# A decoder layer's token mixer: where Cnorm and the layernorm stand in the interleaved streams

### What does this kernel compute?

```python
h = _layernorm(ALPHA * h + _parallel_mixer(h, ...), ln2_g, ln2_b)

def _parallel_mixer(h, w_in, lb, gnorm, pool_w, pool_scale, w_out):
    q, f, i, g, v = jnp.split(h @ w_in, [512, 1024, 1536, 2048], axis=-1)
    q = silu(q); forget = lb + (1 - lb) * sigmoid(f); key = 1 - forget
    o = _hgrn2_chunk_scan(heads(q), heads(key), heads(i), heads(log(forget)))  # chunks of 64, a state of 128x128 for each of 4 heads
    o = o * rsqrt(mean(o * o, -1) + RMS_EPS) * gnorm
    o = o.reshape(b_, s_, 512) * silu(g)
    p = _causal_multiscale_pool(v, pool_w, pool_scale)      # windows 2, 4, 8, 16
    return concatenate([o, p], -1) @ w_out
```

### What does the change do?

Cnorm of unit i-1 moves to the head of the first stream of iteration i, ahead of the chunks of unit i. The layernorm moves from the end of the third stream to the end of the second, and one iteration later. V and A1 use bank 0 alone, Cnorm's gate projection uses bank 1, and its sum of squares uses bank 4.

```diff
             def nbA():
-                rrA[0] ^= 1
-                return (0, 1)[rrA[0]]
+                return 0
...
             def Cnorm(u, hp):
...
-                P.op("pe", mmgroup(psb[6][:, :2 * U], [(onesV, osq2.rearrange("p a b -> p (a b)"))]),
-                     reads=["osq2", "onesV"], writes=[("ps", 6)])
-                P.op("act", lambda e: e.activation(rs2, psb[6][:, :2 * U].rearrange("p (a b) -> p a b", a=2), AF.Ln,
+                P.op("pe", mmgroup(psb[4][:, :2 * U], [(onesV, osq2.rearrange("p a b -> p (a b)"))]),
+                     reads=["osq2", "onesV"], writes=[("ps", 4)])
+                P.op("act", lambda e: e.activation(rs2, psb[4][:, :2 * U].rearrange("p (a b) -> p a b", a=2), AF.Ln,
                                                    bias=RMS_EPS, scale=1.0),
-                     reads=[("ps", 6)], writes=["rs2"])
+                     reads=[("ps", 4)], writes=["rs2"])
...
-                b = nbC()
+                b = 1
...
-            for u in range(NUU + 1):
+            for i in range(NUU + 1):
                 streams = []
-                if u < NUU:
-                    streams.append(lambda u=u: [Bchunk(u, c) for c in range(NCH)])
-                if u + 1 < NUU:
-                    streams.append(lambda u=u: [V(u + 1), A1any(u + 1, H4)])
-                if 1 <= u <= NUU:
-                    def cd(u=u):
-                        for h in H4:
-                            Cpool(u - 1, h)
-                        Dout(u - 1)
-                        if u - 1 < NUU - 1:
-                            layernorm((u - 1) * U, U, gcol, bcol)
-                    streams.append(cd)
+
+                def s1(i=i):
+                    if 1 <= i:
+                        Cnorm(i - 1, 0)
+                        Cnorm(i - 1, 1)
+                    if i < NUU:
+                        for c in range(NCH):
+                            Bchunk(i, c)
+                streams.append(s1)
+
+                def s2(i=i):
+                    if i + 1 < NUU:
+                        V(i + 1)
+                        A1any(i + 1, H4)
+                    if i >= 2:
+                        layernorm((i - 2) * U, U, gcol, bcol)
+                if i + 1 < NUU or i >= 2:
+                    streams.append(s2)
+
+                def s3(i=i):
+                    for h in H4:
+                        Cpool(i - 1, h)
+                    Dout(i - 1)
+                if i >= 1:
+                    streams.append(s3)
                 P.interleave(streams)
-                if u < NUU:
-                    Cnorm(u, 0)
-                    Cnorm(u, 1)
```

### What did one profiled run look like?

One profiled execution on the slowest core, in us unless ns is written; L12 is line 12 of the kernel. 1 busy time (PEld: TensorE's weight loads), 2 busy tenths in 40 slices (PEclk: granted clock), 3 DMA queues, 4 the chain that ended last, 5 costly groups with the idle time before them and its releaser, 6 DMA issues.

```text
span 2026.7 us, 21742 instructions; the slowest of 8 cores (2018.0 to 2026.7 us)
## 1 busy us (share of the span) xinstructions
PE 1536.7 (76%) x7751; PEld 803.4 (40%) x7872; DVE 726.0 (36%) x1036; ACT 634.1 (31%) x1018; POOL 78.9 (4%) x140
## 2 busy tenths in 40 slices
PE   5999999999435655655565445997479999999974
PEld 3444444444123433434343332443234444444433
DVE  2222113241344554554555330245512221323134
ACT  2212013230334344444444320455313220332124
POOL 0000000000100000000000010000000000000000
PEclk9999999999766777877776667999789999999986
DMA  6455344434730000000000048000043435344323
GB/s 146 76 101 100 59 78 76 74 63 83 99 49 1 1 1 1 1 1 0 1 1 1 0 73 114 1 1 1 0 73 73 81 63 97 63 73 81 59 49 145
DMA packets 31833, 104.33 MB, mean 51 GB/s; under 512 B 2160, under 2 KB 17648, under 8 KB 26096
## 3 DMA queue, kind: packets, MB, share of 16 engines
q0 software_dynamic: 26688, 85.07, 25.4%
q1 hardware_dynamic: 5040, 17.87, 2.6%
HBM read 179.61 MB, written 8.39 MB: 93 GB/s over the span
## 4 chain that ended last, share of the span: by engine, by line
PE 67%; DVE 11%; ACT 9%; DMA 6%; issue 6%; another core or an unknown queue 1%; POOL 0%; DVEq 0%; ACTq 0%; POOLq 0%; SPq 0%
PE ps L336 66%; ACT arena L411 3%; DVE arena L407 2%; DVE arena L404 2%; DMA arena<-wv 2%; DMA arena<-x 2%; DMA arena<-wmi 1%; DVE arena L384 1%; PE ps L431 1%; DMA out<-arena 1%; DVE arena L662 1%; DVE arena L799 1%; DMA arena<-wf_in 1%; ACT arena L776 1%
## 5 line engine op out<-in xcount | busy, mean ns | idle before, releaser
L336 PE MATMUL ps<-arena 128*128 128x512 bf16 (+1 forms) x6967 | 1451.4, 371 | 345.6 <-ACT arena L760 104.2
L336 PEld LDWEIGHTS ps<-arena 128*128 128x128 bf16 x7088 | 728.2, 104 | 1050.4 <-issue 411.9
L479 ACT ACTIVATE arena<-ps 128x512 f32<-128x512 f32 x176 | 105.2, 598 | 573.6 <-PE ps L336 567.8
L481 DVE SCALAR_TENSOR_TENSOR arena<-arena,ps 128x512 bf16<-128x512 f32 x176 | 121.0, 687 | 453.6 <-PE ps L336 385.8
L411 ACT ACTIVATE arena<-arena 128x256 f32<-128x256 f32 (+1 forms) x192 | 114.4, 659 | 88.2 <-DVE arena L407 81.2
L499 DVE SCALAR_TENSOR_TENSOR arena<-arena,ps 128x512 f32<-128x512 f32 x64 | 44.0, 687 | 245.5 <-PE ps L336 245.5
L385 ACT ACTIVATE arena<-arena 128x2048 bf16<-128x2048 f32 (+1 forms) x24 | 59.4, 2473 | 173.1 <-DVE arena L499 145.3
L407 DVE TENSOR_TENSOR arena<-arena 128x2048 f32<-128x2048 f32 (+1 forms) x24 | 72.0, 2999 | 2.9 <-DVE arena L404 2.8
L404 DVE TENSOR_TENSOR arena<-arena 128x2048 f32<-128x2048 f32 (+1 forms) x24 | 71.8, 2991 | 0.0
L415 DVE CAST arena<-arena 128x2048 bf16<-128x2048 f32 (+1 forms) x24 | 38.0, 1582 | 94.0 <-ACT arena L411 94.0
L183 POOL DMA_DIRECT2D arena<-wf_in x44 | 28.6, 651 | 852.4 <-PE ps L336 566.4
(11 more groups left out here) (105 smaller groups left out, 783.5 us busy)
## 6 DMA issues: line engine op xcount, KB each, us to landing
arena<-wf_in POOLq DMA_DIRECT2D x44, 1024.0 KB, 9.5
arena<-wf_out POOLq DMA_DIRECT2D x32, 704.0 KB, 7.1
arena<-x SPq DMA_DIRECT2D x16, 512.0 KB, 4.2
out<-arena SPq DMA_DIRECT2D x16, 512.0 KB, 2.6
arena<-wmi POOLq DMA_DIRECT2D x5, 1024.0 KB, 23.5
arena<-wmo POOLq DMA_DIRECT2D x2, 1024.0 KB, 43.7
arena<-wk POOLq DMA_DIRECT2D x2, 1024.0 KB, 17.9
arena<-wv POOLq DMA_DIRECT2D x2, 1024.0 KB, 30.2
```

The costliest lines, as they stand in the source:

```text
L336: ins = e.matmul(out, l, r, start=(i == 0), stop=(i == n - 1))
L479: P.op("act", lambda e, i=i, gb=gb: e.activation(sg[i], psb[gb][:, :TG], AF.Silu), reads=[("ps", gb)], writes=[("sg", i)])
L481: P.op("dve", lambda e, i=i, ub=ub, j=j, tg=tg: e.scalar_tensor_tensor(H[:, j, tg * TG:(tg + 1) * TG], sg[i], 0.5, psb[ub][:, :TG], ALU.mu ...
```

### How long did it take before?

| | before |
|---|---|
| time, median of 2 runs | 2026.02 us (2026.0 to 2026.04) |
| profiled execution, its own time | 2028.29 us |
| its span, slowest core | 2026.7 us (cores 2018.0 to 2026.7) |
| TensorE matmul busy | 1536.7 us (76%) |
| VectorE busy | 726.0 us (36%) |
| ScalarE busy | 634.1 us (31%) |
| GpSimd busy | 78.9 us (4%) |
| granted TensorE clock, mean of this core | 0.868 |

### What did the forecast say?

Chains running alone bound the mixer, no engine being saturated. About 7 us from Cnorm, 1 to 2 us from the layernorm, less 1 us for bank and waits: net 7 us over eight Cnorms, 56 us, giving 1970 us (1932 to 2014).

### Did it help?

Change in run time: -2.3%.

The kernel after takes 1983.44 us (median of 11 runs) against 2027.09 us of the kernel before (median of 10 runs, taken alongside): 43.7 us less. The ratio is put at 0.9765, 95% interval 0.9729 to 0.9801. So it is faster, by 2.0 to 2.7%; that it is faster by over 2% is likely, but the interval just fails to show it. The ratio compares the means of the runs outside the chip's slower state, and one such run of the kernel before, 2051.61 us, lies over 1% above its other seven: without it the ratio would be 0.978, which is also what the two medians give.

What follows compares the result with a forecast made beforehand.

Steps and rivals of the forecast that it cites:

- No engine is saturated; what bounds the mixer is chains that run alone: Mixer iteration of 71.46 us: TensorE busy only 41.66 us; layernorm (14.34 us) and Cnorm (13.60 us) run alone.
- The interleaved stretch grows by 6 to 7 us as Cnorm's 13.6 us vanish: Mixer's 43.5 us three-stream stretch: absorbs Cnorm's work beside V, A1 and pooling, saving about 7 us an iteration.
- One bank in place of two costs 1 us: A1 and V on one PSUM bank: gate groups wait for the previous read; with more interleaved waits, 1 us lost.
- The layernorm gains 1 to 2 us an iteration and stays issued by itself: Layernorm behind V and A1: its 20 operations still issued alone, but following matmuls no longer need Cnorm; 1 to 2 us.
- The strongest way to the other side: Merged stretch: in-order waits add Cnorm's whole 13.6 us, one bank 1 to 2 us; 2035 us; within 2% 0.29, slower 0.08.

### Why was the prediction right, and where its sum was off?

The main cause of the measured outcome is that Cnorm's serial chain now runs beside the other streams. By itself, with V and A1 (the projections and gated queries and keys of the next unit) kept on two PSUM banks, that move made the kernel 0.9718 of before (1971.1 us beside 2030.3), about 57 us less. The layernorm's move alone was worth 19 us (0.9907), and putting V and A1 on one bank cost 32 us (1.0160 in the kernel before; and the kernel after, given a second bank, fell from 0.9765 to 0.9609). 57 and 19 less 32 are 44 us, and 43.7 us were measured, as the difference of the medians.

The prediction said 1970 us, 56 us less: about 7 us for each of eight Cnorms, 1 to 2 us for the layernorm and 1 us against it for the bank, taken as 7 us net, eight times. The direction and the range held (1983.4 us lies in 1932 to 2014), and the mechanism was the right one; the gain came out 12 us smaller. That it came so near is partly luck. The bank cost 24 us more than was counted and the layernorm brought about 10 us more, which hid part of it; and in a full iteration, which the prediction reasoned about, 2.1 us were gained in place of 7 (71.4 to 69.3 us). Point by point:

- "No engine is saturated; what bounds the mixer is chains that run alone" held. Busy times of the three compute engines over the whole kernel are unchanged within 1%, and the time fell from order and banks alone. The granted clock of a full iteration rose from 0.76 to about 0.80, and to 0.83 where a full iteration took 60 us.
- "The interleaved stretch grows by 6 to 7 us as Cnorm's 13.6 us vanish" was nearly right for Cnorm itself. With two banks that stretch took 51.1 us where it had been 43.6 (57.18 less Cnorm's 13.6), 7.5 us more, and Cnorm's move alone took 6.2 us off each full iteration. The rest of its 57 us came at the ends of the loop: 9.0 us in iteration 1 and 16.7 us in the last two.
- "One bank in place of two costs 1 us" is the term that was mis-sized. It costs 4.0 us in each full iteration (71.4 to 75.4 us in the kernel before with bank 0 alone) and 9 us in iteration 0, which has little to put beside it (72.8 to 81.8 us); 32 us in all, where the prediction had 8. The prediction saw a gate group waiting for the read of the one before, a short wait for an activation. What it missed is a longer chain: A1's transposes, which needed only their operand, now also wait until VectorE has read the query projection out of the same bank, and the next projection waits until the transposes have been copied out. TensorE waited at all sixteen groups of transposes, where it had waited at three, and being in order it held up all streams. The chain is shown; its share is not. In the full iterations of the kernel after, about half of what the bank costs is idle time of TensorE, and the other half is longer busy time for the same matmuls (214.1 us with one bank, 204.8 with two), whose cause is open.
- "The layernorm gains 1 to 2 us an iteration and stays issued by itself" was right on the second half only. It stayed exposed in the full iterations (14.44 us, before 14.28) and gained next to nothing there: 71.0 us with the layernorm's move alone, 71.4 before. Its gain came from the ends of the loop, which the prediction never looked at: iteration 1 has no layernorm now (18.6 us less), and in the last two iterations the second stream holds nothing else, so the layernorm starts beside the others (3.1 us less). The exposed ones are five in place of seven. That it was exposed for its place in the longest stream, and not for what it depends on, was shown by giving it a stream of its own: a full iteration fell from 69.3 to 60.0 us, and the kernel to 1937.7 us (0.9555).
- The strongest way to the other side, in-order waits that eat the whole 13.6 us, didn't come. But it was no idle worry: with the single bank, 11.0 of the 13.6 us went back into the interleaved stretch (54.6 us, before 43.6), 3.5 of them by the bank. The waits are there to see: TensorE stood 4.74 us before the second Cnorm's sum of squares, whose square was queued on ScalarE behind other streams' work.

### What carries over to other kernels?

Price a lost PSUM bank by the longest time that one of its users holds it (here a three-activation chain and two VectorE multiplications between the projection and its last read), not by the read of the first; this rule is read from one kernel, and the hold time was not varied. A second bank was worth 32 us here and one was free at no cost, bank 6, which only the layernorm of the same stream used. When streams are taken in turn, count their operations: what stands behind the shortest common length is issued alone, and moving it from the end of one long stream to the end of another changed a full iteration by 1 us at most, while a stream of its own took 9.3 us off each full iteration. And count the first and last iterations by themselves; here they held 34.7 of 45.2 us of a gain that had been predicted for the middle.

### What did the runs show that was not expected?

In the kernel's total the parts of the change add up almost exactly, though they share in-order engines and one bank: Cnorm's move with the single bank (0.9863) and the layernorm's move (0.9907) give 0.977 (measured 0.9765), and the bank costs 1.60% in the kernel before and 1.56% of it in the kernel after. That is closer than the measurement allows to claim, since the interval of the 0.9765 is 0.7% wide; within the mixer the two parts promise 51.3 us less and the kernel after has 45.2.

The granted clock rose where less time was idle, but not only there. The layernorm's stretch stood at 0.58 in one iteration of the kernel before and at 0.85 in one of the kernel after, with twice the matmul time in it; yet two later iterations of the same kernel before have 0.73 there, and the kernel before with bank 0 alone has 0.71 to 0.75 with no more matmul than before (2.41 us). How much of the gain is the clock's was not separated.
